# Decoder layer on 8 cores: the silu's product moved from POOL to DVE, and the joined stage's order of work drawn from new ranks

## The chip, the cores and the metric

The kernel runs on the 8 cores of one Trainium2 chip. The time is that of the slowest core in microseconds (us); the time before is 1200.22 us, the median of 3 runs (1197.07 to 1200.77). All durations below come from one profiled execution, on its slowest core.

## What is computed

One decoder layer over 2048 positions of width 1024, with 16 positions ahead of them, all in float32. The part that the change touches is the first one:

```python
u = rmsnorm(h, attn_pre_norm[l])
q_g, k_g, v_g, a_g, b_g, z_g, q_s, k_s, v_s = jnp.split(u @ w_in[l], split_idx, axis=-1)
...
qkv = jax.nn.silu(causal_dwconv(jnp.concatenate([q, k, v], axis=-1), conv_w))
...
T = lax.linalg.triangular_solve(eye + A, eye, left_side=True, lower=True, unit_diagonal=True)
...
def step(S, inp):
    qk_n, u_n, w_n, qd_n, kd_n, gl_n = inp
    v_new = u_n - jnp.einsum("bhcd,bhde->bhce", w_n, S)
    o = jnp.einsum("bhcd,bhde->bhce", qd_n, S) + jnp.einsum("bhcs,bhse->bhce", qk_n, v_new)
    S = S * gl_n[..., None, None] + jnp.einsum("bhcd,bhce->bhde", kd_n, v_new)
    return S, o
```

After it come stick-breaking attention over 8 heads, the output projection, and a gated feed-forward part with a short convolution.

## The kernel before

The program has three stages with a barrier between them: the joined stage (`project_and_delta`, L85), which projects and runs the gated delta rule; `stick_breaking` (L1610); and `out_and_ffn` (L2129). Each core computes its own 256 output positions, but projects and recurs over all positions before them, so all eight do the same work on shifted data. The change is in the joined stage alone.

The joined stage works on 17 tiles of 128 positions in 6 blocks (`BLOCKS`). Its work is cut into events, each with a part on one or several engines:

- `X1`, `XS`, `X2`: norm of one tile (ScalarE, called ACT here, and POOL), then its transposes on PE (L1407), whose results ACT and DVE take out of PSUM.
- `P b i share`: projection of block b onto 128 channels in three shares of 8 matmuls (L1394). Eight of the nine channel groups of a block, 4 of k and 4 of v, go through a convolution of 4 taps: ACT takes the product out of PSUM twice (L934 with the last tap's weight, L936 as it is), DVE adds three taps (`CV`, L1154), ACT takes tanh (L1006), and `SIL` forms (tanh + 1) times the value, which is silu since the weights were halved. SyncE (SP) stores it (`SO`). There are 48 of these. `Q n share` are the 12 short tiles (4 of q, 4 of z, 4 for the attention's queries, 264 columns each); q has a convolution (`CVQ`) and a silu (`SILQ`), z a silu of its own, which makes 8 more.
- `F1 c`, the front of tile c: products of k with itself and the decay (L1462, L1465), ending on POOL with a copy of the lower blocks into a ring of `ML` slots (L862), and `MS`, the store of the 32x32 diagonal blocks.
- `U i j`: the inverse of batch i of those blocks, two columns at a time on DVE (L1142, L1146), all blocks of the batch across the partitions. `BATCHES` gives the tiles: 0 to 2, 3 to 8, 9 to 13, 14 to 16. `LB` loads a batch, `SI` stores its inverse, `LX` loads it tile by tile.
- `T1` to `T5`: for each tile, what joins the inverse's blocks and prepares the step. `T2` (L1488) needs the inverse and one slot of the ring of lower blocks.
- `KS s`, `SP s`, `SE s`: the recurrence, 34 steps of 64 positions, each with a product on PE (L1517), an operation on DVE (L1293), a product on PE (L1529), the new state on DVE (L1304) and its scaled copy on POOL (L867). Two head groups are one step apart. The last six steps also give outputs (`V`, `O`, `D`, `OT`).

Nothing of this order is written by hand. `schedule()` (L142 to L425) plays the stage through at build time with a duration for each part (`TAKES`) and a rank of the kinds on each engine (`RANK`): an engine that is free takes the event of the lowest rank that can start. What comes out is one fixed list of events for each engine, and each engine carries out its list in order, waiting at its semaphores. A wait for something late thus holds everything that stands behind it on that engine.

The silu on POOL, and the ring's limit in the play-through, read

```python
nc.gpsimd.tensor_scalar(from_, from_, 1.0, None, ALU.add).then_inc(raised_ok, 1)
pool.wait_ge(raised_ok, n + 1)
nc.gpsimd.tensor_tensor(to, from_, to, ALU.mult).then_inc(silu_ok, 1)
...
add(("F1", c), ("TR", c), ("FL", c), ("A3", b), c and ("F1", c - 1), c >= ML and ("T2", c - ML),
```

## Time and profile before

| what | value |
| --- | --- |
| median of 3 runs | 1200.22 us |
| the profiled execution: own time / span of its slowest core | 1206.99 us / 1204.5 us |
| spans of the 8 cores | 1180.5 to 1204.5 us |
| busy in the span: PE, DVE, ACT, POOL | 1015.0, 697.8, 526.2, 483.5 us |
| joined stage, from the start to its last store | 573.5 us |
| mean granted clock of PE on that core | 0.905 |

Busy time is the time in which at least one instruction of the engine ran. The span runs from the first to the last instruction of the core; the run's own time is 2.5 us more. The profiled execution was 6.8 us above the median. The page's 40 slices show the stages: the joined stage fills the first 19, the attention ends near slice 31.

### The profile page before, as it was taken

How to read it: one execution, taken by the hardware profiler on the slowest of the kernel's cores; microseconds unless marked ns; L12 is line 12 of the kernel's file. 1: busy time of each engine (PE TensorE's matmuls, PEld its weight loads, DVE VectorE, ACT ScalarE, POOL GpSimd, SP SyncE). 2: the span in 40 equal slices, each digit the busy share in tenths (PEclk: the TensorE clock that was granted, in tenths of full speed). 3: DMA queues.
4: the chain of work that ended last, by engine and by line, in shares of the span. 5: the costliest groups of instructions: out<-in, count | busy, mean ns of one | idle time of the engine just before them, and what ended most of it. 6: DMA issues, size and time to landing. Idle time of an engine off the chain costs nothing. (4 is left out here: it accounts for less than half of the span.)

```text
span 1204.5 us, 20642 instructions; the slowest of 8 cores (1180.5 to 1204.5 us)
## 1 busy us (share of the span) xinstructions
PE 1015.0 (84%) x7725; PEld 880.4 (73%) x7725; DVE 697.8 (58%) x1189; ACT 526.2 (44%) x1106; POOL 483.5 (40%) x630
## 2 busy tenths in 40 slices
PE   3689859986899777888279999999997389999996
PEld 2678758876788666654178778878785379999995
DVE  3646895668465894733143544454454347999732
ACT  5745434842385334443131322232233366666642
POOL 4759767755466670222023323232322012444200
PEclk9879978978899988677699999999998689999998
DMA  7445655674445334310672303020000743555551
GB/s 222 112 107 130 172 135 129 175 170 112 123 118 123 89 95 96 70 35 1 187 203 72 106 1 106 1 75 1 1 2 1 230 143 122 177 181 186 182 170 35
DMA packets 136898, 132.35 MB, mean 110 GB/s; under 512 B 38144, under 2 KB 120208, under 8 KB 136800
## 3 DMA queue, kind: packets, MB, share of 16 engines
q1 hardware_dynamic: 136800, 131.03, 38.5%
...
## 5 line engine op out<-in xcount | busy, mean ns | idle before, releaser
L1394 PE MATMUL g_ring<-g_u,g_kept 128*128 128x388 f32 (+7 forms) x816 | 142.2, 334 | 23.0 <-DVE g_kept L1201 15.9
L1394 PEld LDWEIGHTS g_ring<-g_u,g_kept 128*128 128x128 f32 (+1 forms) x816 | 125.3, 194 | 32.9 <-issue 20.3
L1829 POOL TENSOR_TENSOR s_a_row<-s_a_row,s_c_row 128x768 f32<-128x768 f32 (+5 forms) x53 | 73.6, 1388 | 185.8 <-DVE s_c_row L1934 185.8
L1394 PE MATMUL g_ring<-g_u,g_left 128*128 128x388 f32 (+2 forms) x720 | 129.7, 336 | 13.1 <-ACT g_stage L936 11.9
L1394 PEld LDWEIGHTS g_ring<-g_u,g_left 128*128 128x128 f32 x720 | 119.8, 197 | 16.4 <-ACT g_stage L936 13.1
L1154 DVE SCALAR_TENSOR_TENSOR g_out<-g_stage,g_conv_w,g_out 128x384 f32<-128x384 f32 (+2 forms) x144 | 108.8, 758 | 35.8 <-ACT g_stage L936 32.2
L2319 DVE TENSOR_TENSOR f_w_lo<-f_w_raw,f_w_hi 128x1024 fp32r<-128x1024 f32 (+1 forms) x76 | 96.5, 1270 | 47.0 <-ACT f_w_hi L2244 46.9
L2035 PE MATMUL s_acc<-s_w_hi,s_u 128*128 128x512 f32 x272 | 91.2, 405 | 22.8 <-DMA s_u<-u_d 19.4
L2380 PE MATMUL f_b_acc<-f_u_hi,f_w_hi 128*128 128x258 f32 x352 | 100.3, 285 | 0.0
L2380 PE MATMUL f_b_acc<-f_u_lo,f_w_hi 128*128 128x258 f32 x352 | 100.2, 285 | 0.0
L2380 PE MATMUL f_b_acc<-f_u_hi,f_w_lo 128*128 128x258 f32 x352 | 99.6, 283 | 0.0
L2035 PE MATMUL s_acc<-s_u,s_w_hi 128*128 128x384 f32 (+2 forms) x384 | 91.0, 324 | 0.0
L2244 ACT CAST f_w_hi<-f_w_raw 128x1024 fp32r<-128x1024 f32 (+1 forms) x76 | 77.2, 1017 | 29.1 <-PE f_b_acc L2380 23.1
L789 POOL TENSOR_SCALAR g_stage<-g_stage 128x384 f32<-128x384 f32 (+3 forms) x56 | 62.6, 1118 | 48.8 <-ACT g_stage L1006 44.6
L1934 DVE TENSOR_TENSOR_SCAN s_c_row<-s_c_row,s_floor 128x385 f32<-128x385 f32 (+2 forms) x84 | 72.0, 896 | 13.7 <-POOL s_c_row L1816 12.6
L2035 PEld LDWEIGHTS s_acc<-s_w_hi,s_u 128*128 128x128 f32 x272 | 52.3, 192 | 37.3 <-DMA s_u<-u_d 19.6
L1954 DVE COPY s_a_t<-s_turned 128x768 f32<-128x768 f32 (+2 forms) x40 | 35.0, 876 | 76.4 <-PE s_turned L2072 76.4
L867 POOL TENSOR_TENSOR g_state_e<-g_state,g_e_last 128x512 f32<-128x512 f32 x33 | 36.9, 1120 | 87.2 <-DVE g_state L1304 86.5
L2035 PEld LDWEIGHTS s_acc<-s_u,s_w_hi 128*128 128x128 f32 x384 | 65.2, 188 | 3.7 <-issue 3.5
L2380 PEld LDWEIGHTS f_b_acc<-f_u_hi,f_w_hi 128*128 128x128 f32 x352 | 66.8, 190 | 0.1
L2380 PEld LDWEIGHTS f_b_acc<-f_u_hi,f_w_lo 128*128 128x128 f32 x352 | 66.8, 190 | 0.0
L2380 PEld LDWEIGHTS f_b_acc<-f_u_lo,f_w_hi 128*128 128x128 f32 x352 | 66.7, 189 | 0.1
...
## 6 DMA issues: line engine op xcount, KB each, us to landing
...
```

Of the source, the lines that this page charges most:

```text
L789: nc.gpsimd.tensor_scalar(from_, from_, 1.0, None, ALU.add).then_inc(raised_ok, 1)
L867: nc.gpsimd.tensor_tensor(state_e[:], state[:, s % 2], e_last[:, s].rearrange("p g q -> p (g q)").unsqueeze(2).to_broadcast([P, GH, P]), A ...
L1154: nc.vector.scalar_tensor_tensor(out=to, in0=src[:, HX - k:HX - k + wid], scalar=w[:, TAPS - k:TAPS - k + 1], in1=to, op0=ALU.mult, op1=AL ...
L1394: last = nc.tensor.matmul(to, weights(tile, wt)[:, k, 0:m], u[:, p, b % 2, k, cols], start=(j == 0), stop=(j == len(parts) - 1))
L1829: nc.gpsimd.tensor_tensor(a_row[0:n, r, 0:heads, 0:w], a_row[0:n, r, 0:heads, 0:w], c_row[0:n, r, 0:heads, 1:w + 1], ALU.mult).then_inc(at ...
L1934: last = nc.vector.tensor_tensor_scan(out=line, data0=line, data1=limit[:, ::-1], initial=1.0, op0=ALU.mult, op1=ALU.max)
L1954: nc.vector.tensor_copy(dst, src).then_inc(ev_ok, 1)
L2035: last = nc.tensor.matmul(to, left[lt], right[rt], start=(k == 0 and x == 0), stop=(k == KT - 1 and x == 2))
L2244: nc.scalar.copy(w_hi[:, un % SPLIT, 0:n], w_raw[:, un % RAW, 0:n]).then_inc(wh_ok, 1)
L2319: nc.vector.tensor_tensor(w_lo[:, un % SPLIT, 0:n], w_raw[:, un % RAW, 0:n], w_hi[:, un % SPLIT, 0:n].bitcast(F32), ALU.subtract).then_inc ...
L2380: last = nc.tensor.matmul(result(r)[:, 0:n], w[:, s, k], right(k, v), start=(first and i == 0), stop=(final and i == len(parts) - 1))
```

## The change

1. `SIL`, `SILQ` and z's silu leave POOL's list and stand in DVE's, as one operation each ((tanh + 1) times the value) in place of two.
2. The ring of lower blocks grows from 8 to 10 slots. The room comes from the table `half_ones`, which shrinks from 128x256 to 128x2 and is read with a repeated column where it is a matmul's operand.
3. The durations and ranks that `schedule()` uses are others, so all five engines' lists change. The four batches of the inverse have the same tiles as before.

```diff
-    KR, VR, ER, VS, ML, OS = 4, 2, 2, 4, 8, 3
+    KR, VR, ER, VS, ML, OS = 4, 2, 2, 4, 10, 3
...
         RANK = {
-            "DVE": "KS SP V TO A1 A2 A3 F1 D QN2 FO OT H X2 U CV CVQ WS",
...
+            "DVE": "H P A3 SILQ FO OT SP A1 A2 KS X2 V WS SIL F1 QN2 D U CV CVQ TO",
...
-        half_ones = m_.sb("half_ones", [P, 2, P])
+        half_ones = m_.sb("half_ones", [P, 2])
...
-            def swish(to, from_, n):
-
-                pool.wait_ge(tanh_ok, n + 1)
-                nc.gpsimd.tensor_scalar(from_, from_, 1.0, None, ALU.add).then_inc(raised_ok, 1)
-                pool.wait_ge(raised_ok, n + 1)
-                nc.gpsimd.tensor_tensor(to, from_, to, ALU.mult).then_inc(silu_ok, 1)
...
+            def swish(to, from_, n):
+
+                dve.wait_ge(tanh_ok, n + 1)
+                nc.vector.scalar_tensor_tensor(out=to, in0=from_, scalar=1.0, in1=to, op0=ALU.add, op1=ALU.mult)\
+                  .then_inc(silu_ok, 1)
...
-                    for m, left in enumerate((half_cum[:], half_ones[:, 0], half_ones[:, 1])):
+                    for m, left in enumerate((half_cum[:], half_ones[:, 0:1].to_broadcast([P, P]), half_ones[:, 1:2].to_broadcast([P, P]))):
...
-                            last = nc.tensor.matmul(bank("FO", c, 1)[:, p * GH * H:(p + 1) * GH * H], half_ones[:, p],
+                            last = nc.tensor.matmul(bank("FO", c, 1)[:, p * GH * H:(p + 1) * GH * H], half_ones[:, p:p + 1].to_broadcast([P, P]),
                                                     g_tri[:, slot].rearrange("p h k -> p (h k)"), start=True, stop=True)
```

**First place: PE, the front of tile 13**, the last front of the third batch (products of k, then the decay, as two rows). Before:

```order
L1529 MATMUL g_b_s<-g_r,g_region 128x128 x4
L1472 MATMUL g_b_t<-g_ident,g_region 128x128 x4
L1462 MATMUL g_b_m<-g_front_k 64x64 x8
L1465 MATMUL g_b_m<-g_g_tri,g_half_later 128x256
L1517 MATMUL g_b_r<-g_state,g_region 64x128 x4
L1479 MATMUL g_b_t<-g_ident,g_region 128x128 x4
L1394 MATMUL g_ring<-g_u,g_left 128x388 x8
L1529 MATMUL g_b_s<-g_r,g_region 128x128 x4
```

And in the changed kernel, where the lines of this part have numbers one lower:

```order
L1461 MATMUL g_b_m<-g_front_k 64x64 x8
L1464 MATMUL g_b_m<-g_g_tri,g_half_later 128x256
L1393 MATMUL g_ring<-g_u,g_left 128x388 x24
L1496 MATMUL g_b_m<-g_y,g_u 32x32 x8
L1393 MATMUL g_ring<-g_u,g_left 128x388 x16
L1505 MATMUL g_b_t<-g_kd,g_x 64x128 x8
L1487 MATMUL g_b_m<-g_x,g_m_low 32x32 x8
L1393 MATMUL g_ring<-g_u,g_left 128x388 x8
L1528 MATMUL g_b_s<-g_r,g_region 128x128 x4
```

Before, tile 13's front stands behind the product for the state of step 14 (the first row), in the seventh channel group of the last block. Now it stands ahead of that of step 6 (the last row), in the sixth group: nine steps, 6 to 14, moved from ahead of it to behind it.

**Second place: PE, step 18**, the first step that needs the third batch's inverse; its state product is the row with `g_b_s`. Before:

```order
L1394 MATMUL g_ring<-g_u,g_kept 128x264 x120
L1488 MATMUL g_b_m<-g_x,g_m_low 32x32 x8
L1394 MATMUL g_ring<-g_u,g_kept 128x264 x8
L1497 MATMUL g_b_m<-g_y,g_u 32x32 x8
L1394 MATMUL g_ring<-g_u,g_kept 128x264 x8
L1506 MATMUL g_b_t<-g_kd,g_x 64x128 x8
L1488 MATMUL g_b_m<-g_x,g_m_low 32x32 x8
L1394 MATMUL g_ring<-g_u,g_kept 128x264 x8
L1529 MATMUL g_b_s<-g_r,g_region 128x128 x4
L1497 MATMUL g_b_m<-g_y,g_u 32x32 x8
L1472 MATMUL g_b_t<-g_ident,g_region 128x128 x4
L1517 MATMUL g_b_r<-g_state,g_region 64x128 x4
```

And in the changed kernel, from step 18 on:

```order
L1528 MATMUL g_b_s<-g_r,g_region 128x128 x4
L1471 MATMUL g_b_t<-g_ident,g_region 128x128 x4
L1393 MATMUL g_ring<-g_u,g_kept 128x264 x8
L1496 MATMUL g_b_m<-g_y,g_u 32x32 x8
L1393 MATMUL g_ring<-g_u,g_kept 128x264 x8
L1516 MATMUL g_b_r<-g_state,g_region 64x128 x4
L1478 MATMUL g_b_t<-g_ident,g_region 128x128 x4
L1393 MATMUL g_ring<-g_u,g_kept 128x264 x8
L1528 MATMUL g_b_s<-g_r,g_region 128x128 x4
L1487 MATMUL g_b_m<-g_x,g_m_low 32x32 x8
L1393 MATMUL g_ring<-g_u,g_kept 128x264 x8
L1505 MATMUL g_b_t<-g_kd,g_x 64x128 x8
```

Before, all 12 short tiles but three shares are done when the first row with a loaded block of the third batch (`g_x,g_m_low`) comes, and none are left behind step 18. Now 18 of the 36 shares stand behind step 18, 17 of them between its state product and that of step 24.

**Third place: DVE, the start of the third batch's inverse** (the rows with 80 partitions). Before:

```order
L1273 TENSOR_REDUCE g_k_sq<-g_decay 128x4
L1304 TENSOR_TENSOR g_state<-g_state_e,g_b_s 128x512
L1293 SCALAR_TENSOR_TENSOR g_r<-g_b_r,g_e_cum,g_v_scaled 128x128 x2
L1154 SCALAR_TENSOR_TENSOR g_out<-g_stage,g_conv_w,g_out 128x384 x3
L1265 TENSOR_TENSOR g_m_w<-g_b_m,g_decay 128x256
L1271 TENSOR_TENSOR g_decay<-g_m_w,g_half_eye 128x256
L1273 TENSOR_REDUCE g_k_sq<-g_decay 128x4
L1142 TENSOR_TENSOR g_outer<-g_blk,g_inv 80x31
L1146 TENSOR_TENSOR g_inv<-g_inv,g_outer 80x31
L1142 TENSOR_TENSOR g_outer<-g_blk,g_inv 80x60
L1146 TENSOR_TENSOR g_inv<-g_inv,g_outer 80x30x2
```

And in the changed kernel:

```order
L1303 TENSOR_TENSOR g_state<-g_state_e,g_b_s 128x512
L1137 SCALAR_TENSOR_TENSOR g_out<-g_stage,g_conv_w,g_out 128x384 x3
L1292 SCALAR_TENSOR_TENSOR g_r<-g_b_r,g_e_cum,g_v_scaled 128x128 x2
L1143 SCALAR_TENSOR_TENSOR g_out<-g_stage,g_out 128x384
L1303 TENSOR_TENSOR g_state<-g_state_e,g_b_s 128x512
L1137 SCALAR_TENSOR_TENSOR g_out<-g_stage,g_conv_w,g_out 128x384 x3
L1125 TENSOR_TENSOR g_outer<-g_blk,g_inv 80x31
L1129 TENSOR_TENSOR g_inv<-g_inv,g_outer 80x31
L1125 TENSOR_TENSOR g_outer<-g_blk,g_inv 80x60
L1129 TENSOR_TENSOR g_inv<-g_inv,g_outer 80x30x2
L1125 TENSOR_TENSOR g_outer<-g_blk,g_inv 80x87
```

Before, the inverse begins after the front of tile 15, when 17 steps are over. Now it begins after the state of step 7, and steps 8 to 15 stand between its columns. The new row with `g_out<-g_stage,g_out` is the silu's product, one for each convolution.

The ranks leave other places much as they were: the first batch's inverse begins after the front of tile 3 and the last channel group of block 1, the second batch's after step 5, as before; and from step 25 to the end PE's list holds the same work but for two small events. POOL's list loses its 56 silus and keeps the rest.

## Rows read from the trace of the kernel before

**Rows 1.** every engine, seven stretches of the joined stage: busy us (count), PEclk, DMA share, GB/s

```profile
0.00:78.00 78.00, 43.56 (x270) 39.38 (x271) 40.62 (x55) 42.48 (x79) 45.45 (x54) 0.87 0.54 152
78.00:191.00 113.00, 95.14 (x599) 87.81 (x598) 84.66 (x163) 54.38 (x118) 85.07 (x105) 0.92 0.58 144
191.00:320.00 129.00, 107.21 (x824) 95.29 (x824) 84.05 (x176) 60.43 (x155) 79.20 (x98) 0.84 0.56 143
320.00:398.00 78.00, 77.76 (x817) 63.95 (x815) 44.39 (x84) 50.39 (x147) 48.37 (x61) 1.00 0.48 123
398.00:469.00 71.00, 52.74 (x449) 49.04 (x449) 51.30 (x96) 22.47 (x47) 41.18 (x47) 0.88 0.34 91
469.00:500.00 31.00, 22.08 (x278) 16.77 (x276) 28.60 (x70) 16.71 (x57) 6.38 (x6) 0.78 0.28 65
500.00:575.00 75.00, 62.59 (x528) 41.36 (x528) 28.35 (x79) 27.72 (x102) 18.02 (x26) 0.73 0.14 30
```

**Rows 2.** timeline: start us, us, engine, line, op, out<-in [idle before <-releaser]

```profile
395.51 0.68 DVE L1304 TENSOR_TENSOR g_state<-g_state_e,g_b_s 128x512 f32<-128x512 f32 x1
...
404.24 0.18 DVE L1142 TENSOR_TENSOR g_outer<-g_blk,g_inv 80x31 f32<-80x31 f32 x1
...
459.81 0.64 PE L1488 MATMUL g_b_m<-g_x,g_m_low 32*32 32x32 f32 x16 [2.31 <-DMA g_x<-inverse]
...
469.06 0.69 DVE L1304 TENSOR_TENSOR g_state<-g_state_e,g_b_s 128x512 f32<-128x512 f32 x1 [8.67 <-PE g_b_s L1529]
...
573.53 0.38 SPq L769 DMA_DIRECT2D y_t<-g_z  x1
```

**Rows 3.** waits, 398 to 469 us: who waited for whom, us, times, longest

```profile
PE g_ring L1394 <- DVE g_kept L1201: 15.9, 5, 5.0
```

**Rows 4.** groups by line, POOL: the silu's two operations

```profile
L789 POOL TENSOR_SCALAR g_stage<-g_stage 128x384 f32<-128x384 f32 (+3 forms) x56 | 62.6, 1118 | 48.8 <-ACT g_stage L1006 44.6 <-ACT g_stage L1010 3.5 <-ACT g_z L950 0.7
L791 POOL TENSOR_TENSOR g_out<-g_stage,g_out 128x384 f32<-128x384 f32 (+2 forms) x48 | 48.0, 1000 | 4.0
L791 POOL TENSOR_TENSOR g_z<-g_stage,g_z 128x264 f32<-128x264 f32 x4 | 7.2, 1804 | 0.3
L791 POOL TENSOR_TENSOR g_q<-g_stage,g_q 128x264 f32<-128x264 f32 x4 | 5.7, 1428 | 0.3
```

**Rows 5.** timeline, groups by form and one line, DVE: tap operations of 384 and 264 columns

```profile
279.92 1.92 DVE L1154 SCALAR_TENSOR_TENSOR g_out<-g_stage,g_conv_w,g_out 128x384 f32<-128x384 f32 x3
...
L1154 DVE SCALAR_TENSOR_TENSOR g_out<-g_stage,g_conv_w,g_out 128x384 f32<-128x384 f32 x96 | 76.8, 802 | 21.9 <-ACT g_stage L936 19.6
...
L1154 DVE SCALAR_TENSOR_TENSOR g_q<-g_stage,g_conv_w,g_q x12: 478/493/1110, 408.3 to 428.4; 128x264 f32<-128x264 f32 x12
```

**Rows 6.** groups by line, DVE: the inverse, both operations of every column

```profile
L1146 DVE TENSOR_TENSOR g_inv<-g_inv,g_outer 48x31 f32<-48x31 f32 (+31 forms) x124 | 58.0, 467 | 4.3
L1142 DVE TENSOR_TENSOR g_outer<-g_blk,g_inv 48x31 f32<-48x31 f32 (+31 forms) x124 | 49.2, 396 | 6.8 <-DMA g_blk<-m_blocks 3.0
```

**Rows 7.** waits, 78 to 320 us

```profile
POOL g_stage L789 <- ACT g_stage L1006: 31.6, 12, 8.1
DVE g_out L1154 <- ACT g_stage L936: 19.7, 10, 4.4
```

**Rows 8.** waits, 40 to 78 us

```profile
PE g_ring L1407 <- ACT g_stage L936: 12.4, 2, 9.4
```

**Rows 9.** timeline, 474 to 477 us: a column beside a POOL operation

```profile
474.93 1.04 POOL L867 TENSOR_TENSOR g_state_e<-g_state,g_e_last 128x512 f32<-128x512 f32 x1 [3.96 <-DVE g_state L1304]
475.07 1.09 DVE L1146 TENSOR_TENSOR g_inv<-g_inv,g_outer 48x175 f32<-48x175 f32 x1
...
476.58 0.35 DVE L1146 TENSOR_TENSOR g_inv<-g_inv,g_outer 48x192 f32<-48x192 f32 x1
```

**Rows 10.** groups by line, PE: products with the table of ones; projection in 398 to 469

```profile
L1454 PE MATMUL g_b_m<-g_g,g_half_ones 128*128 128x12 f32 (+1 forms) x24 | 4.0, 277 | 0.0
...
L1394 PE MATMUL g_ring<-g_u,g_kept 128*128 128x264 f32 (+1 forms) x288 | 43.1, 311 | 16.0 <-DVE g_kept L1201 15.9
```

More of the change, by code:

```diff
@@ L146, in schedule @@
     def schedule():
-        COLS = [0.36 + 0.0018 * (COLUMNS - j) * (j + 1) for j in range(COLUMNS)]
+        COLS = [0.40 + 0.0020 * (COLUMNS - j) * (j + 1) for j in range(COLUMNS)]
         TAKES = {
@@ L154, in schedule @@
             "C2": [("SP", 5.0), ("DMA", 2.0), ("LAG", 2.0), ("POOL", 0.3)], "WL": [("SP", 0.5), ("DMA", 3.0), ("LAG", 2.0)],
-            "WS": [("ACT", 1.1), ("DVE", 1.2)], "X1": [("ACT", 1.3), ("POOL", 1.2)], "XS": [("ACT", 1.1), ("POOL", 2.5)],
+            "WS": [("ACT", 1.1), ("DVE", 1.3)], "X1": [("ACT", 1.3), ("POOL", 1.2)], "XS": [("ACT", 1.1), ("POOL", 2.5)],
             "X2": [("PE", 0.5), ("ACT", 0.6), ("DVE", 0.9)], "H": [("DVE", 0.6)],
-            "CV": [("DVE", 2.0)], "CVQ": [("DVE", 1.5)], "SIL": [("ACT", 0.6), ("POOL", 2.3)], "SO": [("SP", 0.5), ("DMA", 1.2), ("LAG", 2.0)],
-            "SILQ": [("ACT", 0.5), ("POOL", 1.7)], "ST": [("SP", 0.5), ("DMA", 0.8), ("LAG", 2.0)],
+            "CV": [("DVE", 2.0)], "CVQ": [("DVE", 1.5)], "SIL": [("ACT", 0.6), ("DVE", 0.75)], "SO": [("SP", 0.5), ("DMA", 1.2), ("LAG", 2.0)],
+            "SILQ": [("ACT", 0.5), ("DVE", 0.6)], "ST": [("SP", 0.5), ("DMA", 0.8), ("LAG", 2.0)],
             "SPILL": [("SP", 0.6), ("DMA", 3.2), ("LAG", 2.0)],
@@ L162, in schedule @@
             "FL": [("SP", 0.8), ("DMA", 1.8), ("LAG", 2.0)],
-            "F1": [("PE", 1.4), ("ACT", 0.5), ("DVE", 1.4), ("POOL", 3.2)], "MS": [("SP", 2.0), ("DMA", 0.5), ("LAG", 2.0)],
+            "F1": [("PE", 1.4), ("ACT", 0.5), ("DVE", 1.4), ("POOL", 3.6)], "MS": [("SP", 2.0), ("DMA", 0.5), ("LAG", 2.0)],
             "LB": [("SP", 1.0), ("DMA", 2.5), ("LAG", 3.0)], "SI": [("SP", 1.0), ("DMA", 2.5), ("LAG", 2.5)],
             "LX": [("SP", 3.0), ("DMA", 0.5), ("LAG", 2.0)], "LC": [("SP", 1.2), ("DMA", 3.4), ("LAG", 2.5)],
[2 rows of a table removed]
[2 rows of a table added]
             "KS": [("PE", 0.7), ("DVE", 0.9)], "SE": [("POOL", 1.1)], "SP": [("PE", 0.7), ("DVE", 0.8)],
@@ L188, in takes @@
             if kind in ("P", "Q"):
-                after = TAKES[kind] + ([("POOL", 2.0)] if kind == "Q" and SHORT_TILES[what[1]][0] == "z" else [])
+                after = TAKES[kind] + ([("DVE", 0.6)] if kind == "Q" and SHORT_TILES[what[1]][0] == "z" else [])
                 return [("PE", share_time(what))] + (after if what[-1] == SHARES - 1 else [])
@@ L519, in project_and_delta @@
         ring_free = m_.sems("ring_free", RING)
-        tap_ok, taps_in, taps_ok, conv_ok, tanh_ok, raised_ok, silu_ok, convq_ok, qs_stored = (
-            m_.sem(n) for n in "tap_ok taps_in taps_ok conv_ok tanh_ok raised_ok silu_ok convq_ok qs_stored".split())
+        tap_ok, taps_in, taps_ok, conv_ok, tanh_ok, silu_ok, convq_ok, qs_stored = (
+            m_.sem(n) for n in "tap_ok taps_in taps_ok conv_ok tanh_ok silu_ok convq_ok qs_stored".split())
         ab_ps, ain_ok, aneg_ok, aexp_ok, one_ok, ln_ok, soft_ok, g_ok, beta_ok, rate_ok = (
@@ L784, in triangle @@
                 nc.gpsimd.tensor_tensor(g_tri[:, n % 2], heads(half_tri), at(c, g, H), ALU.mult).then_inc(gtri_ok, 1)
[L786 to L791 removed]
             for ev in ORDER["POOL"]:
                 kind, a = ev[0], ev[1:]
[L795 to L805 removed]
+                if kind == "X1":
                     t, = a
@@ L1155, in convolve @@
                                                    in1=to, op0=ALU.mult, op1=ALU.add).then_inc(tap_ok if k < TAPS else sem, 1)
+            def swish(to, from_, n):
+                dve.wait_ge(tanh_ok, n + 1)
+                nc.vector.scalar_tensor_tensor(out=to, in0=from_, scalar=1.0, in1=to, op0=ALU.add, op1=ALU.mult)\
+                  .then_inc(silu_ok, 1)
             for ev in ORDER["DVE"]:
                 kind, a = ev[0], ev[1:]
-                if kind == "X2":
+                if kind == "SIL":
+                    n, w = conv_at[a], width(a[0])
+                    swish(out[:, n % OS, 0:w], stage[:, n % 2, 0:w], n)
+                elif kind == "SILQ":
+                    n, = a
+                    swish(q[:, SHORT_TILES[n][1]], stage[:, n % 2, 0:QW], len(CONVS) + n)
+                elif kind == "Q":
+                    n = a[0]
+                    dve.wait_ge(evac_ok, NBK * NL + n + 1)
+                    swish(z[:, SHORT_TILES[n][1]], stage[:, n % 2, 0:QW], len(CONVS) + n)
+                elif kind == "X2":
                     t, h = a
@@ L2497 @@
         "half_eye": (row % 64 == col[:, 0:64]).astype(np.float32),
-        "half_ones": np.stack([np.repeat(row // 64 == n, P, 1) for n in range(2)], axis=1).astype(np.float32),
+        "half_ones": np.stack([row[:, 0] // 64 == n for n in range(2)], axis=1).astype(np.float32),
         "sb_norm_pair": a(np.asarray(sb_norm_w[0]).reshape(4, P).T),
```

13 lines of the change are left out of this document (1 added, 12 removed), and 12 rows, old and new, of tables (RANK, TAKES).

## The prediction

> **What bounds the kernel now.** I read four views, in this order: the busy time of every engine in stretches of the joined stage, the timeline at the places where the recurrence stands still, the waits in single stretches, and the groups by line for prices. The other two stages are not edited and start behind a barrier, so I look only at the stage that ends with the store at 573.5 us [rows 2].
>
> The stretches show one engine near its limit. PE is busy 461 of 575 us (the sum of the seven first figures), and its 114 us of idle time lie as follows: 34.4 before 78 us; 17.9 up to 191; 21.8 up to 320; 0.2 up to 398; 18.3 up to 469; 8.9 up to 500; 12.4 after that [rows 1]. Since PE's total work hardly changes, a gain is a cut in these numbers. DVE is next: 84.7 of 113 us and 84.1 of 129 us in the second and third stretch, but 44.4 of 78 us in the fourth, where PE is full.
>
> Why PE idles after 398 us stands in the timeline [rows 2]. The state of step 17 is made at 395.5 us. The third batch's inverse starts only at 404.2 us, the first product with its result comes at 459.8 and the state of step 18 at 469.1 us. The recurrence stands still for 73.6 us. PE has only the 36 shares of the short tiles to fill it, and 15.9 us of its idle time there end with a weight's lower part from DVE [rows 3], which does the inverse at the same time. When the recurrence goes on, PE has little else: 22.1 us busy of 31 [rows 1].
>
> **The change, term by term.**
>
> *A. The third batch's inverse comes earlier.* On PE tile 13's front moves ahead of step 6, and on DVE the inverse moves between steps 7 and 16. So the wait of 73.6 us disappears as a wait. PE work of steps 6 to 17 and of the short tiles fills it instead, and the work is the same. What the move gives is the 18.3 + 8.9 = 27.2 us of PE's idle time between 398 and 500 us. Behind step 18, 17 shares now stand up to step 24, at 43.1/288 x 8 = 1.20 us each [rows 10], so 20.4 us; with the 22.1 us busy there before, PE has 42.5 us of work for six steps that took 31 us without it. There PE becomes the limit and the 8.9 us should go almost wholly. Of the 18.3 us I take half: DVE's lower parts of the weights still have to come between columns. Term: -17. Bounds: 0 (the waits only move) and -27.
>
> *B. The cover that the fourth stretch had is gone.* The old order had PE full for 78 us because DVE was light. Now DVE has there an inverse more, (58.0 + 49.2)/4 = 26.8 us [rows 6], and eight silus' products of 0.64 us: 44.4 + 26.8 + 5.1 = 76.3 us against PE's 77.8. Two engines that are equally full and wait for each other in fixed order lose time: in the second and third stretch, with DVE near 70%, PE idled 39.7 of 242 us, or 16%. At that rate the stretch, 78 us of work, would take 93, which is +15; the row that shows no loss gives 0.2 [rows 1]. The load is nearer to the first, but the work from the short tiles is now there as filler. Term: +8, between 0 and +15.
>
> *C. The silu's product on DVE.* POOL's two operations, 123.5 us for 56 silus [rows 4], go. DVE gets 56 operations. The nearest row is a tap of the same form: three of 384 columns in 1.92 us, so 0.64 each, and 0.49 for 264 columns [rows 5]. 32 x 0.64 + 24 x 0.49 = 32 us of DVE work. In exchange a silu leaves the chain of a convolution 1.5 us sooner (123.5/56 = 2.2 against 0.6 to 0.7), and the two staging buffers and the PSUM banks behind them come free sooner. But POOL waited 31.6 us for tanh in these stretches [rows 7] with nothing important behind it, and DVE will now wait for tanh with convolutions and inverse columns behind it. DVE waited there 19.7 us for ACT anyway [rows 7], so part of this falls together. Both effects are of the size of the stretches' idle time, 39.7 us. Term: -5, between -15 and +16 (half of POOL's wait).
>
> There is a second effect on DVE. A column's operation took 1.09 us beside a POOL operation of 1.04 us, and the next, larger one took 0.35 us alone [rows 9]. So POOL's work slows DVE's, and of POOL's 324 us in the stage [rows 1] 38% goes. The 96 taps of 384 columns show the price: 0.80 us each on average, against 0.64 alone [rows 5], so 96 x 0.16 = 15.4 us. I take it that a third of such losses goes, about POOL's share in them, which pays back a part of the 32 us; it is inside the -5. The Trainium skill, "SBUF — State Buffer", section "Who interferes with whom", says that a DVE instruction with two SBUF inputs and a GpSimd instruction that reads SBUF exclude each other for the whole instruction. By that rule, and the trace agrees in the pair of rows 9, every silu that leaves POOL also takes a block off DVE, and the sum would come out nearer to the fast rival's below.
>
> *D. The start.* The wait of 12.4 us before transposes up to 78 us, 9.4 in one piece [rows 8], ends with ACT and DVE work that ran beside silus and norms on POOL. Without silus the norms come sooner. Term: -4, between 0 and -9.4.
>
> *E. The rest.* The 10 slots let tile 13's front stand ahead of tile 5's `T2`, which 8 would not; alone they cost nothing. `half_ones` with a repeated column is in 34 of PE's products; 24 of them take 4.0 us in all [rows 10], so I take 0, and even doubled they would add 4, beside projection work. Its load is smaller by 130 KB at the start, hidden by the first tile's norm. SP issues the same loads and stores in another order; `LB 2` and `SI 2` now stand amid the stores of the last block, and SP waits there for the front's store and for the inverse. I take 0, since the loads of k behind them go to a ring of four slots and the stores come from a ring of three; if that cover fails, ACT waits for a stored buffer and PE for ACT, at the rate of B's upper bound. From step 25 on the lists are alike: 0.
>
> Sum: -17 + 8 - 5 - 4 = **-18 us**. The profiled execution took 1206.99 us for a span of 1204.5, 6.8 us above the median, so it would be 1189 there and **1182 us** against the median of 1200.2.
>
> **The rivals.**
>
> *DVE's list holds everything (slower).* Each product waits for tanh, and tanh may stand on ACT behind a norm or a tile's scaling. If the waits of POOL, 31.6 us in the two stretches [rows 7], come on DVE undiminished, PE idles as much more, since PE there already waits for what DVE frees. With A and D at my values and B at its upper bound that makes -17 - 4 + 31.6 = +10.6 (B's 15 against what the shorter silu gives): **1211 us**. It decides from about 21 us of added waits. For it: DVE is at 75% in the second stretch. Against it: the new list puts another piece of work between most convolutions and their silu.
>
> *The swap gives nothing (same).* DVE has 32 us more, B is at its upper bound of 15, D fails, and A's 17 is used up: -17 + 15 = -2: **1199 us**. The Trainium skill, "Perfetto Trace Analysis", section "Optimizing Scalar/DVE Operations", says of moving work between GpSimd and DVE that it might not help, since they share a read port. By that rule term C is 0. For it speaks that POOL and DVE are equally loaded in the second stretch, 85.1 and 84.7 us [rows 1].
>
> *DVE gets faster than I think (much faster).* If the whole 15.4 us of the taps' loss goes and the inverse's alike, DVE's added work is paid back; C is then -15, B 0 and D -6: -17 - 15 - 6 = -38: **1162 us**. For it speaks rows 9, against it that POOL keeps its long norm and scaling operations.
>
> *The change doesn't do what it says:* if SP's loads of the third batch came late, step 18 would still wait. That would look like the second rival.
>
> **How the numbers follow.** Forecast 0.48, slower rival 0.20, no gain 0.14, much faster 0.18. The range takes in the much faster case and reaches halfway into the slower one: 1162 to 1208 us. A measurement of this kernel can tell about 0.3%, 3.6 us. Faster by more: the forecast, the fast rival and a part of the one near 1199, in all 0.68. Within: 0.13. Slower: 0.19.
>
> **What would show it.** In the profile of the changed kernel: the joined stage's last store near 555 us. Step 17 to step 18 in under 15 us in place of 73.6. PE idle between step 18 and step 24 under 4 us. DVE's silu near 0.65 us per operation, and its taps' mean under 0.75. DVE's waits for tanh under 20 us in all. Wrong would be the forecast if PE's idle time before step 6 grows by more than 20 us, with tanh as what DVE waited for, or if step 18 still waits for a load.

## The result, and the profile after

The changed kernel takes **1133.83 us** (median of 4 runs, 1130.46 to 1138.67) against 1200.49 of the kernel before on the same chip: a ratio of 0.946 [0.940, 0.951], 66 us faster. In another set it took 1140.83 us (6 runs, 1130.25 to 1146.04) against 1202.09, a ratio of 0.949 [0.945, 0.954]. The forecast of 1182 us had the direction and not the size: the time lies below the range. In some executions of every kernel here the cores of one die show a lower granted clock and the time is longer; the ratios leave these executions out, the medians and ranges do not, and where fewer than half of a kernel's executions are free of it (2 of 5 for fill_on_pool, 1 of 6 each for old_durations and norm_and_filled_gaps) no ratio is given.

The profiled execution took 1130.46 us; its slowest core is core 1. Every engine in the seven stretches that [rows 1] has for the kernel before:

```profile
0.00:78.00 78.00, 44.88 (x280) 39.91 (x281) 42.70 (x63) 43.91 (x82) 34.81 (x44) 0.87 0.52 146
78.00:191.00 113.00, 100.63 (x668) 93.14 (x666) 89.20 (x189) 57.56 (x126) 51.02 (x74) 0.95 0.62 153
191.00:320.00 129.00, 124.32 (x1044) 112.64 (x1046) 103.91 (x226) 75.92 (x189) 58.42 (x91) 0.99 0.64 156
320.00:398.00 78.00, 70.62 (x809) 59.02 (x808) 70.81 (x158) 44.91 (x132) 33.64 (x43) 0.93 0.61 148
398.00:469.00 71.00, 66.65 (x774) 53.76 (x772) 48.20 (x111) 42.26 (x132) 17.26 (x20) 0.90 0.37 86
469.00:500.00 31.00, 27.84 (x187) 16.51 (x186) 10.69 (x30) 9.79 (x39) 6.67 (x11) 0.83 0.00 1
500.00:575.00 75.00, 50.30 (x277) 40.71 (x278) 25.36 (x38) 20.91 (x39) 16.42 (x38) 0.75 0.58 185
```

The last row is mostly the attention. Above it, the third row has 1044 of PE's products in the 129 us that held 824 before, and PEclk, the column behind the engines, is 0.99 where it was 0.84.

The timeline of the changed kernel, at the places of [rows 2] (first column of the third batch, state of step 17, the first product with its result, state of step 18, last store):

```profile
328.82 0.18 DVE L1125 TENSOR_TENSOR g_outer<-g_blk,g_inv 80x31 f32<-80x31 f32 x1
...
383.39 0.68 DVE L1303 TENSOR_TENSOR g_state<-g_state_e,g_b_s 128x512 f32<-128x512 f32 x1
...
391.70 0.44 PE L1487 MATMUL g_b_m<-g_x,g_m_low 32*32 32x32 f32 x16
...
400.47 0.69 DVE L1303 TENSOR_TENSOR g_state<-g_state_e,g_b_s 128x512 f32<-128x512 f32 x1
...
503.35 0.38 SPq L769 DMA_DIRECT2D y_t<-g_z  x1
```

The third batch's inverse starts at 328.8 us and no longer behind step 17. From step 17 to step 18 it is 17.1 us, where it was 73.6. The last store comes 70.2 us sooner. What PE did between these places (cut at states of step 17, 18 and 24):

```profile
78.00:383.50 305.50, 281.61 (x2358) 252.40 (x2356) 251.64 (x543) 170.95 (x430) 136.28 (x202) 0.97 0.63 154
383.50:400.50 17.00, 16.46 (x181) 14.64 (x182) 14.68 (x36) 8.80 (x22) 7.14 (x5) 0.80 0.44 112
400.50:434.50 34.00, 34.00 (x411) 29.30 (x409) 31.95 (x69) 23.17 (x68) 6.45 (x6) 1.00 0.45 114
434.50:503.00 68.50, 58.46 (x530) 39.00 (x528) 25.42 (x70) 28.29 (x103) 18.02 (x26) 0.80 0.15 32
```

PE is full from the state of step 18 to that of step 24, where 8.9 us of idle time lay before. DVE's groups by line, for [rows 5] and [rows 6], with the silu's product in three tiles:

```profile
L1137 DVE SCALAR_TENSOR_TENSOR g_out<-g_stage,g_conv_w,g_out 128x384 f32<-128x384 f32 (+2 forms) x144 | 93.4, 649 | 21.7 <-ACT g_stage L919 18.0
L1129 DVE TENSOR_TENSOR g_inv<-g_inv,g_outer 48x31 f32<-48x31 f32 (+31 forms) x124 | 54.9, 443 | 4.3
L1125 DVE TENSOR_TENSOR g_outer<-g_blk,g_inv 48x31 f32<-48x31 f32 (+31 forms) x124 | 47.1, 380 | 2.6
L1143 DVE SCALAR_TENSOR_TENSOR g_out<-g_stage,g_out 128x384 f32<-128x384 f32 (+2 forms) x48 | 28.8, 607 | 3.2 <-DVE g_u L1163 1.8 <-ACT g_stage L989 1.1
L1143 DVE SCALAR_TENSOR_TENSOR g_z<-g_stage,g_z 128x264 f32<-128x264 f32 x4 | 1.9, 464 | 1.5 <-ACT g_z L933 1.5
L1143 DVE SCALAR_TENSOR_TENSOR g_q<-g_stage,g_q 128x264 f32<-128x264 f32 x4 | 1.6, 427 | 0.0
```

The 56 new operations take 32.3 us, as estimated. DVE waits only 2.6 us ahead of them for ACT (1.1 us in the row of `g_out`, 1.5 in that of `g_z`). The same 144 taps took 108.8 us before (mean 758 ns), as the group of that kernel shows, now 93.4:

```profile
L1154 DVE SCALAR_TENSOR_TENSOR g_out<-g_stage,g_conv_w,g_out 128x384 f32<-128x384 f32 (+2 forms) x144 | 108.8, 758 | 35.8 <-ACT g_stage L936 32.2
```

The inverse took 107.2 us [rows 6] and takes 102.0. So 15.4 + 5.2 = 20.6 us of the 32.3 are paid back inside DVE's operations.

Last, the joined stage in one window for each kernel, before (573.5 us) and after (503 us):

```profile
0.00:573.50 573.50, 461.08 (x3754) 393.60 (x3754) 361.96 (x721) 274.58 (x703) 323.68 (x395) 0.87 0.45 116
```

```profile
0.00:503.00 503.00, 435.42 (x3754) 375.25 (x3754) 366.39 (x777) 275.12 (x703) 202.70 (x283) 0.93 0.53 132
```

The same 3754 products kept PE busy for 461.1 us and then for 435.4. The prediction held this figure fixed. PE's busy time times its mean clock is 461.1 x 0.87 = 401 and 435.4 x 0.93 = 405: the work is the same, the clock was not.

### The profile page after: what moved, and what is told of

Read it like the earlier page. It is cut to its first block and busy times, and to the rows that moved or that the text cites. A ratio compares the mean times of both kernels' runs of the same rounds, so it can differ in the third digit from the quotient of the medians.

```text
span 1128.7 us, 20584 instructions; the slowest of 8 cores (1110.1 to 1128.7 us)
## 1 busy us (share of the span) xinstructions
PE 991.3 (88%) x7725; PEld 863.8 (77%) x7725; DVE 702.3 (62%) x1245; ACT 526.7 (47%) x1106; POOL 362.3 (32%) x518
## 5 line engine op out<-in xcount | busy, mean ns | idle before, releaser
L1393 PE MATMUL g_ring<-g_u,g_kept 128*128 128x388 f32 (+7 forms) x816 | 137.2, 322 | 4.3 <-DVEq L1168 2.7
L1828 POOL TENSOR_TENSOR s_a_row<-s_a_row,s_c_row 128x768 f32<-128x768 f32 (+5 forms) x53 | 73.6, 1388 | 185.8 <-DVE s_c_row L1933 185.8
L1393 PEld LDWEIGHTS g_ring<-g_u,g_kept 128*128 128x128 f32 (+1 forms) x816 | 118.1, 182 | 13.7 <-issue 4.1
L2034 PE MATMUL s_acc<-s_w_hi,s_u 128*128 128x512 f32 x272 | 94.0, 417 | 17.0 <-DMA s_u<-u_d 14.9
L1137 DVE SCALAR_TENSOR_TENSOR g_out<-g_stage,g_conv_w,g_out 128x384 f32<-128x384 f32 (+2 forms) x144 | 93.4, 649 | 21.7 <-ACT g_stage L919 18.0
L850 POOL TENSOR_TENSOR g_state_e<-g_state,g_e_last 128x512 f32<-128x512 f32 x33 | 36.8, 1115 | 98.3 <-DVE g_state L1303 97.8
L2034 PE MATMUL s_acc<-s_u,s_w_lo 128*128 128x384 f32 (+2 forms) x192 | 61.1, 318 | 0.0
```

The lines of the kernel that those rows point to most:

```text
L850: nc.gpsimd.tensor_tensor(state_e[:], state[:, s % 2], e_last[:, s].rearrange("p g q -> p (g q)").unsqueeze(2).to_broadcast([P, GH, P]), A ...
L1137: nc.vector.scalar_tensor_tensor(out=to, in0=src[:, HX - k:HX - k + wid], scalar=w[:, TAPS - k:TAPS - k + 1], in1=to, op0=ALU.mult, op1=AL ...
L1393: last = nc.tensor.matmul(to, weights(tile, wt)[:, k, 0:m], u[:, p, b % 2, k, cols], start=(j == 0), stop=(j == len(parts) - 1))
L1828: nc.gpsimd.tensor_tensor(a_row[0:n, r, 0:heads, 0:w], a_row[0:n, r, 0:heads, 0:w], c_row[0:n, r, 0:heads, 1:w + 1], ALU.mult).then_inc(at ...
L2034: last = nc.tensor.matmul(to, left[lt], right[rt], start=(k == 0 and x == 0), stop=(k == KT - 1 and x == 2))
```

## A ledger for every kernel

Each kernel below carries the same 3754 products. Its joined stage (called the stage from here on) can be split by PE alone. For each of the eight cores of the profiled execution, PE's idle time (time minus busy time) is cut at two places, the first product of block 1 and step 17's state product; PE's busy time is the fourth part. "Step 17 to 18" is the distance of the two steps' state products on PE. The numbers are medians of the eight cores in us, so the parts need not add up to the stage exactly; the time is the median of the runs:

| kernel | idle to block 1 | block 1 to step 17 | after step 17 | PE busy | step 17 to 18 | stage | time |
| --- | --- | --- | --- | --- | --- | --- | --- |
| before | 34.4 | 40.2 | 36.6 | 459.3 | 74.0 | 572.6 | 1200.5 |
| changed | 33.5 | 24.0 | 9.7 | 426.6 | 15.9 | 495.0 | 1133.8 |
| changed_again | 33.1 | 23.7 | 10.2 | 430.7 | 17.2 | 499.5 | 1140.8 |
| silu_on_dve_old_lists | 33.3 | 30.6 | 36.2 | 446.2 | 71.5 | 547.9 | 1188.4 |
| silu_on_pool_new_lists | 36.7 | 44.1 | 11.6 | 434.8 | 21.1 | 527.8 | 1168.4 |
| eight_slots | 34.4 | 20.8 | 29.9 | 442.8 | 28.1 | 529.2 | 1166.7 |
| old_both | 34.3 | 22.9 | 25.5 | 439.9 | 37.8 | 522.8 | 1165.1 |
| old_ranks | 35.7 | 25.7 | 28.5 | 438.4 | 36.9 | 528.7 | 1168.3 |
| echo_on_pool | 36.8 | 31.1 | 10.7 | 443.6 | 19.0 | 520.4 | 1155.1 |
| fill_on_pool | 37.2 | 26.4 | 11.2 | 439.9 | 20.5 | 515.0 | 1155.8 |
| norm_on_dve | 26.0 | 21.5 | 9.7 | 427.6 | 17.5 | 486.1 | 1127.1 |

From before to changed: -1 at the start, -16 up to step 17, -27 behind it, and -33 of PE's busy time. That is, but for a rest of 1, the 77.6 us between the stages. The changed kernel profiled again (changed_again) shows how well such parts repeat: within 0.5 us for the idle parts, 4 us for the busy one. The executions profiled stood 6.8 us above and 3.4 us below their medians, which is why the medians are only 66 apart. The stage of "before" in the table is thus some 7 us longer than that of an execution at its median would be, and every gain against it is read with that in mind.

PE's busy time times its mean granted clock over the stage, again the median of the cores, is 401 to 406 us in all eleven rows. So where PE's busy time differs in this table, it is the clock that differs and not the work. The table is bookkeeping, though: it doesn't say that a stage gets shorter by what its busy time gets shorter, as PE can wait for something else instead.

## The experiments

Times stand against the kernel before in the same set: 1198.49 us for the first four, 1200.67 for the next four, 1202.09 for the last four.

**The silu alone** (silu_on_dve_old_lists). The kernel before, with the product on DVE at the moment at which the play-through had it on POOL:

```diff
+        silus = [ev for ev in timed["POOL"] if ev[1][0] in ("SIL", "SILQ", "Q")]
+        order["POOL"] = [what for at_, what in timed["POOL"] if what[0] not in ("SIL", "SILQ", "Q")]
+        order["DVE"] = [what for at_, what in sorted(timed["DVE"] + silus, key=lambda ev: ev[0])]
```

> The kernel before, with its five lists of events as they were, except that each silu's product leaves POOL's list and stands in DVE's list at the moment at which the play-through had begun it on POOL. If the order is what gains (theory 1), this gives little: the recurrence still stands still for some 70 us between steps 17 and 18, and the time is 1185 to 1200. If the silu's place is what gains (theory 2: a shorter chain of the convolution and less blocking of DVE by POOL), it gives most of the 66 us: 1140 to 1155, with PE's idle time between 78 and 320 us falling from 39.7 to about 17 us. Slower than 1200 would mean that DVE's wait for tanh costs what I feared.

Measured: 1188.42 us, ratio 0.989 [0.984, 0.993], some 13 us faster. The ledger puts 10 us in the idle time up to step 17 and 13 in PE's busy time. The wait at step 18 stays, as theory 1 has it.

**The order alone** (silu_on_pool_new_lists). The changed kernel, and the same lines the other way: the silus go back to POOL's two operations.

> The changed kernel, with its five lists as they are, except that the silu's two operations are back on POOL, placed by the moments of the play-through. Theory 1 (order): 1140 to 1155, step 18 still follows step 17 within 20 us. Theory 2 (silu): 1175 to 1200, because convolutions are again held by POOL and DVE's operations stretched; taps' mean back near 0.80 us from 0.65.

Measured: 1168.39 us, ratio 0.974 [0.970, 0.979], about 31 us faster. The wait at step 18 is gone (21 us), and with it 25 us of PE's idle time behind step 17; up to step 17 it idles 4 us more. So term A does not need the silu. The time lies between the ranges of the two theories, and both have a part: the taps take 102.2 us (710 ns each, 649 in the changed kernel) and the inverse 115.1 (102.0). And 13 + 31 is 44, not 66: the silu is worth 28 to 35 us on the new lists, by which measurement of the changed kernel is taken, and 13 on the old ones. In the ledger it takes 20 us of idle time between block 1 and step 17 from the new lists and 10 from the old.

**The slots** (eight_slots). The changed kernel, replanned for the old ring:

```diff
-    KR, VR, ER, VS, ML, OS = 4, 2, 2, 4, 10, 3
+    KR, VR, ER, VS, ML, OS = 4, 2, 2, 4, 8, 3
```

> The changed kernel with 8 slots of lower blocks in place of 10, played through again. If the 10 slots matter by letting tile 13's front stand ahead of tile 5's T2, the third batch's inverse starts later by the work of a few steps and the time rises by 5 to 15 us (1139 to 1149). If they don't, 1134 within 4 us.

Measured: 1166.71 us, ratio 0.972 [0.968, 0.976], 33 us slower than the changed kernel's first measurement and 26 than its second, more than either expectation. Tile 13's front now stands ahead of step 8, the third batch's columns between steps 12 and 18, and no short tile is left behind step 18. Steps 17 and 18 are 28 us apart, and 20 of the 27 us that were won behind step 17 are lost. DVE's work is the same: its taps and the inverse take 193.9 us against 195.4. This is a part of what the prediction booked under A, with the slots as what makes it possible. The play-through shows the converse too: the kernel before, given 10 slots and nothing else, comes out with five lists that are the same event for event. So the slots are worth only what the ranks make of them. (The exact new lists can't run with 8 slots: PE's list has tile 13's front ahead of tile 5's `T2`, which would have to free the slot.)

**Ranks or durations** (old_both, old_ranks, old_durations). All have the silu on DVE and 10 slots. old_both draws the lists from the old ranks and the old durations, old_ranks from the old ranks and the new durations, old_durations from the new ranks and the old durations. The old ranks with the silu's place:

```diff
-            "DVE": "H P A3 SILQ FO OT SP A1 A2 KS X2 V WS SIL F1 QN2 D U CV CVQ TO",
+            "DVE": "KS SP V TO A1 A2 A3 F1 D QN2 FO OT H X2 P SILQ SIL U CV CVQ WS",
```

> The changed kernel (silu on DVE, 10 slots, half_ones with a repeated column), but the play-through has the old ranks and the old durations; only the silu's part is entered for DVE, after the norm's transposes and before the inverse's columns. On PE tile 13's front then stands ahead of step 7 and the third batch's columns run from step 11 to step 18. Theory 1: the slots and the silu on DVE give the gain and any ranks would find it: 1130 to 1145 us. Theory 2: the exchanged ranks and new durations carry a good part: 1150 to 1175 us.

> As the changed kernel, with its durations, but the old ranks (the silu's part on DVE after the norm's transposes). Tile 13's front stands ahead of step 9, the third batch's columns between steps 12 and 18, and 17 shares of short tiles are left behind step 18. If what counts is that the front is done early enough that step 18 does not wait: like the changed kernel plus some 10 us, 1145. If the ranks matter by the order in detail: 1160 or more, with PE idle spread over all stretches.

> The changed kernel with the new ranks, but the old durations in the play-through (the silu's entered for DVE). Tile 13's front stands ahead of step 6 as in the changed kernel, the third batch's columns between steps 8 and 16, 12 shares of short tiles behind step 18. If the ranks alone give the gain: 1130 to 1142 us. If the lists are tuned to their last event and any other draw loses: 1150 or more.

Measured: 1165.12 us (ratio 0.970 [0.963, 0.977]), 1168.28 us (0.977 [0.970, 0.983]) and 1154.18 us (median of 6, 1149.84 to 1237.35). Against the changed kernel's two measurements old_both loses 24 to 31 us, old_ranks 27 to 34 and old_durations 13 to 20. Theory 2 of old_both stands. old_durations has the front and the columns at the same steps as the changed kernel, and 12 shares of short tiles behind step 18 in place of 18; it still loses. On its cores 0 to 3 PE idles 30.0 us from block 1 to step 17 and 15.2 behind it, where those of the changed kernel have 24.7 and 9.8. For the old ranks the ledger tells where the loss is: the front is early too (ahead of step 7 or 9), but the columns end at step 18, steps 17 and 18 are 37 us apart, and 25.5 and 28.5 us of idle time remain behind step 17. Before step 17 old_both idles even 1 us less than the changed kernel.

**Why POOL's silus cost what they do** (echo_on_pool, fill_on_pool). Both are the changed kernel with extra work in POOL's list, whose result nothing reads, at the moments at which the play-through has the silus on DVE. As the silus on POOL did, it first waits for tanh. The first reads and multiplies, the second only writes zeros:

```diff
+                    nc.gpsimd.tensor_scalar(echo[:, 0:w], w_row[:, 0:w], 1.0, None, ALU.mult).then_inc(raised_ok, 1)
+                    pool.wait_ge(raised_ok, n + 1)
+                    nc.gpsimd.tensor_tensor(echo[:, 0:w], w_row[:, P:P + w], w_row[:, 0:w], ALU.mult).then_inc(echo_ok, 1)
...
+                    for m in range(6):
+                        nc.gpsimd.memset(echo[:, 0:w], 0.0).then_inc(echo_ok, 1)
```

> The changed kernel, silu on DVE, but POOL also carries out, at each silu's place, two operations of at most 272 columns on data of its own, whose result nobody uses (extra work, not part of the computation). It brings back three quarters of the silu's load and of its reads on POOL without the chain through POOL. If blocking between POOL's reads and DVE's two-input operations is the main part of the silu's gain, the taps' mean goes back to 0.75 us or more and the time rises by more than half of what silu_on_pool_new_lists loses. If the shorter chain is the main part, it rises by less than a third of that.

> The changed kernel, and at each silu's old place in POOL's list six memsets of up to 272 columns (bf16) to a buffer that nothing reads: they keep POOL busy about as long as the two operations of echo_on_pool but read nothing. Theory 1: what hurts is POOL's reading of SBUF beside DVE: time near 1136, taps' mean near 0.65 us. Theory 2: what hurts is that POOL's other work (state copies, norms) comes later: near echo_on_pool's, 1150 to 1158, taps' mean near 0.65. Both hurting: in between.

Measured: 1155.08 us (ratio 0.963 [0.960, 0.966]) and 1155.84 us (median of 5, 1149.77 to 1242.42). Both lose 14 to 22 us to the changed kernel, by which of its measurements is taken; their stages are 25 and 20 us longer than its first, 21 and 16 than its second. In the ledger more than half of this is PE's busy time (17 and 13 us against the first). In the groups of fill_on_pool's profile, its POOL work, DVE's taps and the inverse:

```profile
L801 POOL MEMSET g_echo<- 128x272 bf16 (+2 forms) x336 | 108.7, 323 | 59.4 <-ACT g_stage L1004 33.4 <-ACT g_stage L947 8.0 <-ACT g_stage L1008 1.4
...
L1152 DVE SCALAR_TENSOR_TENSOR g_out<-g_stage,g_conv_w,g_out 128x384 f32<-128x384 f32 (+2 forms) x144 | 95.0, 660 | 23.7 <-ACT g_stage L934 20.0
L1144 DVE TENSOR_TENSOR g_inv<-g_inv,g_outer 48x31 f32<-48x31 f32 (+31 forms) x124 | 52.3, 422 | 4.3
L1140 DVE TENSOR_TENSOR g_outer<-g_blk,g_inv 48x31 f32<-48x31 f32 (+31 forms) x124 | 50.8, 410 | 2.6
```

And in echo_on_pool's:

```profile
L1153 DVE SCALAR_TENSOR_TENSOR g_out<-g_stage,g_conv_w,g_out 128x384 f32<-128x384 f32 (+2 forms) x144 | 98.2, 683 | 22.3 <-ACT g_stage L935 18.7
L1141 DVE TENSOR_TENSOR g_outer<-g_blk,g_inv 48x31 f32<-48x31 f32 (+31 forms) x124 | 58.6, 473 | 2.7
L1145 DVE TENSOR_TENSOR g_inv<-g_inv,g_outer 48x31 f32<-48x31 f32 (+31 forms) x124 | 56.1, 452 | 4.3
```

Against the changed kernel's 93.4 and 102.0 us, the reading POOL work makes DVE's operations 4.8 + 12.7 = 17.5 us longer, the writing one 1.6 + 1.1 = 2.7. The Trainium skill, "SBUF — State Buffer", section "Who interferes with whom", says that a DVE instruction with two SBUF inputs contends with a GpSimd instruction that reads SBUF and not with one that only writes it; the trace agrees. Yet both kernels take the same time within 1 us, and their stages differ by 5. So the block of DVE, real as it is, is at most a small part of this loss. What the two have in common is in POOL's list: 107 to 109 us more of work, and with it the waits for tanh, 59.4 us of idle time ahead of the memsets of fill_on_pool. Behind both stand the norms and the scaled copies of the state. Two waits of fill_on_pool, on its slowest core:

```profile
PE g_ring L1421 <- POOL g_x_in_t L818: 22.5, 4, 15.0
...
DVE g_state L1318 <- POOL g_state_e L865: 4.1, 2, 3.1
```

In the changed kernel the first is 16.9 us and the second isn't there. But echo_on_pool, which loses as much, has

```profile
PE g_ring L1422 <- POOL g_x_in_t L819: 17.0, 4, 11.9
```

so one core's wait does not carry the loss. Over the eight cores PE's waits in the stage that end with any POOL work come to 18.9 us in the changed kernel, 24.6 in echo_on_pool and 27.7 in fill_on_pool (means). Of the 33 us of stage that the silu is worth on the new lists (527.8 to 495.0), 16 to 25 can thus be brought back by filling its places in POOL's list. Whether it is the work there or the waiting for tanh in front of it isn't shown, as no kernel has the one without the other. The rest, a shorter chain from a convolution to its silu among it, wasn't taken apart.

**POOL one step further** (norm_on_dve). The tile's scaling, on ACT and then on POOL, becomes one DVE operation:

```diff
-                    nc.gpsimd.tensor_tensor(x_slot(t)[0:n], x_slot(t)[0:n], w_row[0:n], ALU.mult).then_inc(u_ok, 1)
...
-                    nc.scalar.activation(x_slot(t)[0:n], x_slot(t)[0:n], ACT.Copy, scale=rstd_x[0:n, t:t + 1])\
-                      .then_inc(scaled_ok, 1)
...
+                    nc.vector.scalar_tensor_tensor(out=x_slot(t)[0:n], in0=x_slot(t)[0:n], scalar=rstd_x[0:n, t:t + 1],
+                                                   in1=w_row[0:n], op0=ALU.mult, op1=ALU.mult).then_inc(u_ok, 1)
```

> The changed kernel, and one step further: the tiles' scaling by the norm, on ACT (Copy with a scale) and then on POOL (times the weight row, 17 x 2.4 us), becomes one DVE operation, at POOL's place in the play-through. POOL loses about 41 us, ACT about 19, DVE gains 17 operations of 1.1 to 1.3 us. If POOL's load is what costs (echo_on_pool lost 21 us for 107 us of it), some 8 us are won there and the start's chain gets 17 x 2 us shorter, of which the part before 78 us counts: 1115 to 1125 us. If DVE's list is the limit: 1134 to 1150.

Measured: 1127.10 us, ratio 0.940 [0.934, 0.947], 6.7 us below the changed kernel's first time, with intervals that overlap; I expected up to 1125. The stage is 9 us shorter, 7.5 of them at the start.

**The clock** (changed_again, filled_gaps, norm_and_filled_gaps). The first is the changed kernel once more. The second keeps PE busy in six of its waits by transposes that nothing reads, and the third puts such filling into norm_on_dve. The edit of the second:

```diff
+                    for m in range({(3, 1): 36, (5, 0): 16, (5, 1): 5, (9, 1): 12, (10, 0): 22, (11, 0): 8}.get((t, h), 0)):
+                        nc.tensor.transpose(b_s[:, 0, 0], ident[:], ident[:])
                     pe.wait_ge(u_ok, t + 1)
```

> The changed kernel unaltered, as the measure for the next two on the same chip: 1130 to 1138 us.

> The changed kernel with PE busy in six of its waits before 190 us (8.3, 4.0, 1.2, 2.7, 4.8 and 1.7 us long): ahead of these transposes' waits stand 36, 16, 5, 12, 22 and 8 transposes of the identity into a bank of PSUM that nothing uses yet, each about 0.165 us. No useful work is added or taken away. Theory 1, that the granted clock falls with the gaps and that the work behind them pays for it: 50 to 60 us granted well over 0.50, 60 to 78 over 0.74, 155 to 170 over 0.66, the transposes behind the waits 0.17 us instead of 0.27, block 1's first product some 2 us earlier and the time 3 to 6 us shorter than the changed kernel's. Theory 2, that the clock's dips cost nothing of their own: the same time or up to 4 us more, by filling that outlasts a wait.

Measured: 1140.83 us (ratio 0.949 [0.945, 0.954]) and 1129.72 us (7 runs, 1127.75 to 1140.95; 0.942 [0.939, 0.946]). 99 products more, and 11 us less by the medians. But the ratios' intervals overlap by 0.001, and the changed kernel's first measurement (1133.83 us, ratio 0.946 [0.940, 0.951]) is only 4 us away, so the profile has to carry it. PE's timeline of the changed kernel (core 1):

```profile
54.74 1.09 PE L1406 MATMUL g_ring<-g_ident,g_inv 128*128 128x128 f32 x4 [8.29 <-ACT g_stage L919]
...
61.52 1.09 PE L1406 MATMUL g_ring<-g_ident,g_x_in_t 128*128 128x128 f32 x4 [3.98 <-DVE g_u L1163]
63.84 1.09 PE L1406 MATMUL g_ring<-g_ident,g_x_in_t 128*128 128x128 f32 x4 [1.24 <-DVE g_u L1163]
64.59 11.58 PE L1393 MATMUL g_ring<-g_u,g_left 128*128 128x276 f32 x72
```

And of filled_gaps (also core 1), where the rows of L1403 are the filling:

```profile
57.69 3.27 PE L1403 MATMUL g_b_s<-g_ident 128*128 128x128 f32 x16
61.92 0.63 PE L1408 MATMUL g_ring<-g_ident,g_x_in_t 128*128 128x128 f32 x4 [0.96 <-DVE g_u L1163]
62.38 0.71 PE L1403 MATMUL g_b_s<-g_ident 128*128 128x128 f32 x5
64.24 0.63 PE L1408 MATMUL g_ring<-g_ident,g_x_in_t 128*128 128x128 f32 x4 [1.15 <-DVE g_u L1163]
64.98 9.38 PE L1393 MATMUL g_ring<-g_u,g_left 128*128 128x276 f32 x72
```

The same 72 products begin 0.4 us later and are 1.8 us sooner done: 9.38 us instead of 11.58; four transposes take 0.63 instead of 1.09. In the windows of the changed kernel (first) and of filled_gaps (second) the granted clock of 60 to 78 us is 0.99 instead of 0.74, and of 50 to 60 us 0.68 instead of 0.50, which is the lower of the two levels, 1.2 GHz:

```profile
50.00:60.00 10.00, 2.79 (x12) 2.42 (x12) 7.85 (x6) 7.93 (x14) 9.04 (x7) 0.50 0.58 119
60.00:78.00 18.00, 15.25 (x92) 13.94 (x93) 10.76 (x20) 5.48 (x13) 1.68 (x4) 0.74 0.28 84
```

```profile
50.00:60.00 10.00, 5.64 (x30) 5.43 (x29) 7.48 (x6) 8.32 (x14) 9.04 (x7) 0.68 0.70 131
60.00:78.00 18.00, 15.78 (x114) 13.90 (x113) 11.70 (x21) 6.27 (x15) 2.08 (x4) 0.99 0.43 99
```

So a gap costs itself and then slower products behind it, as theory 1 has it. The Trainium skill, "TensorE: Matmul & The Clock Gate", section "HAM oscillation — how this bites in real kernels", has the rule that idle gaps bring PE back to its lower level; the trace agrees (0.50 from 50 to 60 us, around the end of the wait of 8.29 us).

What this does for the whole stage is another matter. Moments in us, medians of the eight cores:

| kernel | block 1 starts | block 3 starts | block 5 starts | state of step 17 | stage |
| --- | --- | --- | --- | --- | --- |
| changed | 76.3 | 179.3 | 282.1 | 383.9 | 495.0 |
| changed_again | 75.9 | 178.9 | 282.9 | 385.0 | 499.5 |
| filled_gaps | 74.2 | 175.6 | 282.2 | 384.5 | 494.6 |

Block 3 starts 3.3 to 3.7 us sooner, and by block 5 the lead is gone, though nothing is filled behind 190 us. The stages differ by 0.4 and 4.9 us, and what there is of this arises behind step 17. So the local gain is shown, and that the kernel as a whole gained by the filling is not. What took the lead back wasn't looked into.

> norm_on_dve with the same kind of filling in its five waits before 190 us (28, 6, 10, 8, 22 transposes). If both gains hold and add up: 1120 to 1124 us against 1134. If the filling costs: 1127 to 1132.

Measured: 1125.88 us (median of 6, 1122.79 to 1164.87), 15 us below the changed kernel in the same set. By its median it is the fastest version here, but only 1.2 us under norm_on_dve in another set, which these runs can't tell apart. The pattern is that of filled_gaps: block 3 starts at 166.3 us where norm_on_dve has 169.8, block 5 at 270.1 in both.

## Why the prediction was wrong

The stage's change by the ledger is -77.6 us; the prediction's sum was -18. The difference of 60 us lies in PE's busy time (-33, which had no term), in the idle time up to step 17 (B and C together: predicted +3, measured -16) and in A (predicted -17, measured -27); D went the other way by 3.

- **The missing term, PE's own work: -33 us.** "Since PE's total work hardly changes, a gain is a cut in these numbers" is the step that failed most. The number of products did not change, their duration did: the granted clock rose from 0.87 to 0.93, and busy time times clock stayed. [Rows 1] showed how far it moves: 0.84 in the third stretch and 1.00, the higher level, in the fourth. That the clock falls with a gap and that filling the gap gives it back is shown by filled_gaps for one place. How much of the 33 us each gap is answerable for isn't shown: the kernel before also had stretches like 200 to 215 us, where PE was busy 14.84 of 15 us at a clock of 0.66, with 1.41 us as its last wait before. Nor is it shown that the stage got 33 us shorter by it, as filled_gaps lost its lead again.
- **A, the inverse earlier: predicted -17, measured -27**, its own outer bound, with the mechanism as described. It gives 25 also without the silu, and 7 with 8 slots. Step 17 to 18 is 17.1 us, not under 15 as foretold; PE's idle time between steps 18 and 24 is 0.0, under the 4 foretold. I had halved the gain of the short tiles' stretch for DVE's late lower parts, and PE idled 0.5 of 17 us there.
- **B, the lost cover: predicted +8.** The stretch from 320 to 398 us does idle now, 7.4 us where it was 0.2, and in silu_on_pool_new_lists, which has the new order without the silu on DVE, the idle time from block 1 to step 17 is 4 us more. The sign and about the size were right; in the kernel as changed C more than covers it.
- **C, the silu on DVE: predicted -5, between -15 and +16; measured -10 of idle time on the old lists and -20 on the new.** The price of the 56 operations was right (32.3 us against 32). Two things were mis-sized. The prediction took a third of 15.4 us back from the 96 taps of 384 columns; they gave 11.9 (76.8 to 64.9 us), all 144 taps 15.4 and the inverse 5.2, so DVE is busy only 4.4 us longer in all (362.0 to 366.4). And the silus' places in POOL's list, which the prediction took from [rows 7] as waiting with nothing important behind it, cost 14 to 22 us of time when they are filled again. The feared waits for tanh came to 2.6 us.
- **D, the start: predicted -4, measured -1.** The wait of 9.4 us is still 8.3. What shortens the start is a shorter chain of the norm: with the scaling on DVE the idle time up to block 1 falls from 33.5 to 26.0 us. The silus beside it cost about 3 us on the new lists (36.7 in silu_on_pool_new_lists) and 1 on the old (34.4 against 33.3).
- **E: the slots and the table.** The prediction said that the slots cost nothing and let the front stand early; that holds, and eight_slots puts a size on it: with 8 slots the same ranks give 26 to 33 us less. The table of ones was priced rightly too: 24 products take 3.6 us against 4.0.

```profile
L1453 PE MATMUL g_b_m<-g_g,g_half_ones 128*128 128x12 f32 (+1 forms) x24 | 3.6, 258 | 0.0
```

- **The rivals.** None came true as a time. The mechanism of the fast one did, in DVE's operations, and its 1162 us was still 28 too slow, since it too held PE's work fixed. (The second rival's sum, 1200.2 - 2, gives 1198 and not 1199.) The slower one's waits for tanh didn't come, and step 18 didn't wait for a load.
